# Retention of two layers by chunks with a carried state, on operands that the projections write in time order

**Profiler page.** How to read it: one execution, slowest core, us unless ns; L and a number is a source line. 1 busy time by engine, 2 the same in 40 slices (tenths; PEclk the granted TensorE clock), 3 DMA queues, 4 the chain that set the end, 5 groups by cost and what they waited for, 6 DMA issues and landing times.

```text
span 2532.0 us, 38420 instructions
## 1 busy us (share of the span) xinstructions
PE 2272.2 (90%) x13176; PEld 1834.2 (72%) x13176; DVE 1629.7 (64%) x2344; ACT 1344.8 (53%) x1843; POOL 803.9 (32%) x622
## 2 busy tenths in 40 slices
PE   3899998999589999999973999989959999999994
PEld 1888996764377777777752889967547777777773
DVE  2433325673578888888868424256458888888885
ACT  2221125631178878878853212255127887887883
POOL 2210004330044444444435200052014444444441
PEclk6999999999689999999996999999969999999997
DMA  7355312211489999999943462222269999999983
GB/s 283 119 193 197 109 51 82 86 51 50 193 302 353 359 353 344 354 355 348 356 154 131 163 209 90 67 82 85 92 248 340 335 349 354 340 347 345 343 324 122
DMA packets 114126, 573.51 MB, mean 227 GB/s; under 512 B 23409, under 2 KB 24433, under 8 KB 90993
## 3 DMA queue, kind: packets, MB, share of 16 engines
q1 hardware_dynamic: 94448, 551.18, 59.0%
q0 software_dynamic: 19584, 21.03, 2.4%
HBM read 576.32 MB, written 44.56 MB: 245 GB/s over the span
## 4 chain that ended last, share of the span: by engine, by line
PE 76%; DVE 7%; issue 7%; ACT 4%; DMA 3%; POOL 2%; POOLq 1%; SPq 0%; DVEq 0%; ACTq 0%
PE PS L1099 35%; PE PS L906 20%; PE PS L1027 4%; PE PS L1008 3%; ACT w_hi L1352 3%; PE PS L1126 2%; PE PS L842 2%; PE PS L995 2%; PE PS L937 2%; PE PS L952 1%; PE PS L969 1%; PE PS L1080 1%; DVE arena L1886 1%; DVE arena L1556 1%; PE PS L1021 1%
## 5 line engine op out<-in xcount | busy, mean ns | idle before, releaser
L1856 DVE TENSOR_TENSOR w_lo<-arena,w_hi 128x1024 fp32r<-128x1024 f32 x640 | 827.4, 1326 | 132.5 <-ACT w_hi L1352 113.4
L1352 ACT ACTIVATE w_hi<-arena 128x1024 fp32r<-128x1024 f32 x768 | 800.6, 1062 | 118.6 <-PE PS L1099 111.8
L906 PE MATMUL PS<-wc_hi,h_hi 128*128 128x256 f32 x1408 | 411.5, 292 | 26.5 <-DVE h_lo L1564 21.4
L813 POOL TENSOR_TENSOR w_lo<-arena,w_hi 128x1024 fp32r<-128x1024 f32 x128 | 351.4, 2745 | 202.1 <-ACT w_hi L1352 202.1
L906 PE MATMUL PS<-wc_lo,h_hi 128*128 128x256 f32 x1408 | 403.1, 286 | 0.0
L906 PE MATMUL PS<-wc_hi,h_lo 128*128 128x256 f32 x1408 | 403.0, 286 | 0.0
L1099 PE MATMUL PS<-w_lo,x_hi 128*128 128x512 f32 x1024 | 324.1, 398 | 5.7
L1099 PE MATMUL PS<-w_hi,x_hi 128*128 128x512 f32 x1024 | 317.1, 391 | 4.3 <-ACT w_hi L1352 4.3
L906 PEld LDWEIGHTS PS<-wc_hi,h_hi 128*128 128x128 f32 x1408 | 274.9, 195 | 61.5 <-issue 61.5
L1099 PE MATMUL PS<-w_hi,x_lo 128*128 128x512 f32 x1024 | 316.4, 390 | 0.0
L906 PEld LDWEIGHTS PS<-wc_hi,h_lo 128*128 128x128 f32 x1408 | 275.2, 195 | 0.0
(11 more groups left out here) (176 smaller groups left out, 3112.5 us busy)
## 6 DMA issues: line engine op xcount, KB each, us to landing
arena<-in_exp_w_gate SPq DMA_DIRECT2D x64, 2048.0 KB, 8.7
arena<-in_exp_w_up SPq DMA_DIRECT2D x64, 2048.0 KB, 8.1
arena<-in_exp_w_down SPq DMA_DIRECT2D x64, 2048.0 KB, 8.2
arena<-in_w_in SPq DMA_DIRECT2D x64, 512.0 KB, 3.3
arena<-in_ada_w SPq DMA_DIRECT2D x20, 1024.0 KB, 4.9
bc<-in_ada_w SPq DMA_DIRECT2D x20, 1024.0 KB, 4.9
arena<-y_d SPq DMA_DIRECT2D x20, 512.0 KB, 8.1
arena<-in_ada_w SPq DMA_DIRECT2D x4, 2048.0 KB, 14.6
```

The lines of the kernel that those rows point to most:

```text
L813: pool.tensor_tensor(w_lo[u % 3][:, :, :], raw(s, u), w_hi[u % 3][:, :, :].bitcast(F32), ALU.subtract).then_inc(S(l, "wlo_pool"), 1)
L906: mm = pe.matmul(bank[:, tile * HC:(tile + 1) * HC], x[:, kk, t * P:(t + 1) * P], y[w % 3][:, k, :], start=(kk == 0 and i == 0 and tile == 0),
L1352: act_e.activation(w_hi[u % 3][:, :, :], raw(s, u), ACT.Copy).then_inc(S(l, "whi_ready"), 1)
L1856: dve.tensor_tensor(dst, src, hi.bitcast(F32), ALU.subtract).then_inc(S(l, ready), 1)
```

**Starting point.**

- device time, median of 3: 2531.95 us (2531.5 to 2533.55)
- profiled execution, its own time: 2533.99 us
- its span: 2532.0 us
- mean granted TensorE clock: 0.947
- PE busy: 2272.2 us (90%)
- DVE busy: 1629.7 us (64%)
- ACT busy: 1344.8 us (53%)
- POOL busy: 803.9 us (32%)
- layer 0 retention products, first to last head normalised: 470 to 562 us
- layer 1 retention products, first to last value product: 1712 to 1777 us

**Reference program.**

```python
def _retention_chunkwise(q, k, v, log_g, s0):     # C = RET_CHUNK = 128
    ...
    intra = jnp.where(diff >= 0, jnp.exp(jnp.maximum(diff, 0.0)[None] * log_g[:, None, None]), 0.0)
    q_dec = jnp.exp((pos[:, None] + 1.0) * log_g[None, :])[None, :, :, None]
    k_dec = jnp.exp((C - 1.0 - pos)[:, None] * log_g[None, :])[None, :, :, None]
    c_dec = jnp.exp(C * log_g)[None, :, None, None]
    ...
    def step(s, blk):
        qb, kb, vb = blk
        scores = jnp.einsum('bihd,bjhd->bhij', qb, kb) * intra
        o = jnp.einsum('bhij,bjhe->bihe', scores, vb) + jnp.einsum('bihd,bhde->bihe', qb, s) * q_dec
        s = s * c_dec + jnp.einsum('bjhd,bjhe->bhde', kb * k_dec, vb)
        return s, o
    ...

def _bidir_retention(q, k, v, g_f, g_b, log_g, s_f, s_b):
    o_f = _retention_chunkwise(q, k, v, log_g[0], s_f)
    o_b = flip(_retention_chunkwise(flip(q), flip(k), flip(v), log_g[1], s_b))   # shortened
    return _head_norm(o_f) * silu(g_f) + _head_norm(o_b) * silu(g_b)             # shortened
```

**Patch.** Scores are made only within a chunk of 128 tokens in time order (four products of 128 x 128 a head, two more for the context). What comes from earlier chunks goes through a carried state per direction: keys are transposed and scaled by a decay per row (ScalarE), multiplied with the values (TensorE, five products a direction), and summed into states with a decay per chunk (VectorE). An output tile is then two products: the weighted scores with the values, and queries scaled by a decay (GpSimd for the forward direction, VectorE for the backward one) with the state. Decays are made once a layer at the end of attention, for a chunk only, so the large distance tables are no longer loaded. Outputs are copied to SBUF by ScalarE before their statistics; ScalarE normalises (before: VectorE) and GpSimd gates.

For the chunks, values and gates are projected for tokens in time order by reading the transposed activations with a stride of four as the stationary operand; rotated queries and keys are put into time order when they are copied out of PSUM. The transposed activations are themselves written in a permuted order within a tile by two copies instead of one. The output's transposes are put back in column order when copied, and each copy writes into all four latent tiles.

```diff
@@ projections, TensorE
+                                by_time = w // 4 >= 5 and t < LAT
+                                at = slice(t, SEQ, LAT) if by_time else slice(t * P, (t + 1) * P)
+                                mm = pe.matmul(bank[:, tile * HC:(tile + 1) * HC], x[:, kk, at],
-                                mm = pe.matmul(bank[:, tile * HC:(tile + 1) * HC], x[:, kk, t * P:(t + 1) * P],
                                                y[w % 3][:, k, :], start=(kk == 0 and i == 0 and tile == 0),
@@ front, ScalarE (VectorE's low part is split in the same way)
-                    act_e.activation(h_hi[:, 4 * half:4 * half + 4, t * P:(t + 1) * P],
-                                     PS[6 + half][:, :].rearrange("p (a b) -> p a b", a=4), ACT.Copy)\
-                        .then_inc(S(l, "hT_ready"), 1)
+                    for out, src in h_columns(h_hi, t, half):
+                        i = act_e.activation(out, src, ACT.Copy)
+                    i.then_inc(S(l, "hT_ready"), 1)
@@ end of attention, ScalarE
+                link(act_e.activation(key_dec, key_log, ACT.Exp, bias=lnscale))
+                link(act_e.activation(chunk_dec, chunk_log, ACT.Exp))
+                for r in range(RH):
+                    lgs = [decay[:, (l * 2 + d) * RH + r:(l * 2 + d) * RH + r + 1] for d in range(2)]
+                    for d in range(2):
+                        act_e.activation(in_tile(pair_dec[:, r, d, :]), by_row(row_delta[:, d, :]), ACT.Exp,
+                                         bias=lnscale, scale=lgs[d])
+                    act_e.activation(in_tile(query_dec[:, r, 0, :]), by_row(row_count), ACT.Exp, bias=lgs[0], scale=lgs[0])
+                    last = act_e.activation(in_tile(query_dec[:, r, 1, :]), by_row(row_count), ACT.Exp,
+                                            bias=chunk_log[:, RH + r:RH + r + 1], scale=minus_log[:, r:r + 1])
+                last.then_inc(S(l, "dec_ready"), 1)
                 meet(act_e, "act_e")
@@ retention, TensorE (the loop before goes)
+                def scores_and_keys(h):
+                    if h >= 1:
+                        pe.wait_ge(S(l, "w_mult"), 3 * h)
+                    for i in range(LAT):
+                        c = slice(i * P, (i + 1) * P)
+                        mm = pe.matmul(LAT_S[:, c], kbT[:, h, c], qbT[:, h, c], start=True, stop=True)
+                    mm.then_inc(S(l, "sc_done"), 1)
+                    for i in range(LAT):
+                        c = slice(i * P, (i + 1) * P)
+                        mm = pe.transpose(LAT_K[:, c], kbT[:, h, c], ident[:, :])
+                    mm.then_inc(S(l, "sc_done"), 1)
...
+                def key_values(h):
+                    pe.wait_ge(S(l, "kr_ready"), h + 1)
...
+                    for d, order in enumerate(((4, 5, 0, 1, 2), (5, 4, 3, 2, 1))):
+                        for n, t in enumerate(order):
+                            bank, at = (KV[d], n) if n < 4 else (KV[2], d)
+                            mm = pe.matmul(bank[:, at * P:(at + 1) * P], K_at[:, d, n, :],
+                                           vb[:, t, h * RD:(h + 1) * RD], start=True, stop=True)
+                    mm.then_inc(S(l, "kv_done"), 1)
+                def outputs(h):
+                    pe.wait_ge(S(l, "w_mult"), 3 * h + 3)
+                    pe.wait_ge(S(l, "qf_ready"), h + 1)
+                    pe.wait_ge(S(l, "s_ready"), h + 1)
...
+                            pe.matmul(o, W_at[h % 2][:, d, i, :], v[:, i, :], start=True, stop=False)
+                            state = (i if d == 0 else LAT - 1 - i) + 1
+                            mm = pe.matmul(o, Q_at[h % 2][:, d, i, :], S_at[:, d, state, :], start=False, stop=True)
+                        mm.then_inc(S(l, "o_done"), 1)
...
+                scores_and_keys(0)
+                key_values(0)
+                for h in range(RH):
+                    if h + 1 < RH:
+                        scores_and_keys(h + 1)
+                    outputs(h)
+                    if h + 1 < RH:
+                        key_values(h + 1)
@@ retention, VectorE
+                def states(h):
+                    dve.wait_ge(S(l, "kv_done"), h + 1)
+                    if h >= 1:
+                        dve.wait_ge(S(l, "o_done"), parts * h)
+                    for n in range(5):
+                        for d in range(2):
+                            new = PS[3 + d][:, n * P:(n + 1) * P] if n < 4 else PS[1][:, d * P:(d + 1) * P]
+                            if n == 0:
+                                i = dve.tensor_copy(S_at[:, d, 0, :], new)
+                            else:
+                                dec = chunk_dec[:, d * RH + h:d * RH + h + 1]
+                                i = dve.scalar_tensor_tensor(S_at[:, d, n, :], S_at[:, d, n - 1, :], dec, new,
+                                                             ALU.mult, ALU.add)
+                        if n < 4:
+                            link(i)
+                    i.then_inc(S(l, "s_ready"), 1)
...
+                weights_and_queries(0)
+                states(0)
+                for h in range(RH):
+                    if h + 1 < RH:
+                        weights_and_queries(h + 1)
+                    if h >= 1:
+                        head_shift(h - 1)
+                    if h + 1 < RH:
+                        states(h + 1)
+                    head_stats(h)
+                head_shift(RH - 1)
@@ retention, ScalarE
+                key_rows(0)
+                for h in range(RH):
+                    if h + 1 < RH:
+                        key_rows(h + 1)
+                    if h >= 1:
+                        normalise(h - 1)
+                    evac_outputs(h)
+                normalise(RH - 1)
@@ output product, TensorE
-                            pe.wait_ge(S(l, "mt_evac"), t + 1)
+                            pe.wait_ge(S(l, "mt_evac"), max(LAT, t + 1))
```

More of the change, by code:

```diff
@@ L127, in build @@
         rinv = cut(NT * NAH)
[L128 to L131, removed]
+        mv = cut(12 * 2)
+        hvar = cut(12)
+        hrstd = cut(12)
+        hshift = cut(12)
+        row_at = cut(2)
+        key_dec = cut(2 * RH)
+        chunk_dec = cut(2 * RH)
         wgt = cut(2 * NT)
@@ L202, in build @@
         mix = hTf[:, 4 * TOK:8 * TOK].rearrange("p (a b) -> p a b", a=NT)
-        delta = [area(36 * K, (3, 2, SEQ)), area(0, (3, 2, SEQ))]
-        dec = [area(12 * K + i * 512, (512,)) for i in range(4)]
-        Wd = [area(20 * K + i * D, (2, SEQ)) for i in range(3)]
+        W_at = [area(i * 6 * K, (2, NT, P)) for i in range(2)]
+        K_at = area(16 * K, (2, 5, P))
+        Q_at = [area(21 * K + i * 5 * K, (2, 5, P)) for i in range(2)]
+        S_at = area(31 * K, (2, 5, P))
+        pair_dec = area(36 * K, (RH, 2, P))
+        query_dec = area(40 * K, (RH, 2, P))
+        row_delta = area(44 * K, (2, P))
+        row_count = area(45 * K, (P,))
+        bnst = area(45 * K + P, (12 * 6,))
+        minus_log = area(45 * K + 208, (RH,))
+        key_log = area(45 * K + 216, (2 * RH,))
+        chunk_log = area(45 * K + 224, (2 * RH,))
+        o_lat = [area(46 * K, (2, LAT, P)), bc[3][:, :].rearrange("p (a b c) -> p a b c", a=2, b=LAT)]
+        o_ctx = [area(50 * K, (2, 2, P)), area(132 * K, (2, 2, P))]
         mix_gate = [area(52 * K + i * D, (D,)) for i in range(2)]
         wo0 = area(60 * K, (KD, CH))
-        dctx = area(32 * K, (2, 2, CTX))
-        ofb = [area(48 * K + i * 512, (512,)) for i in range(2)]
         mixT = area(QB, (4, TOK))
@@ L316, in build @@
         SEMS = {(None, n): sem(n) for n in NAMES if n not in KEPT}
-        SEMS.update({(l, n): sem(f"{n}_{l}") for l in range(DEPTH) for n in KEPT})
+        SEMS.update({(l, n): sem(f"{n}_{l}") for l in range(DEPTH) for n in KEPT
+                     if l < DEPTH - 1 or n not in ("next_in", "y_in4", "y_in5")})
         met = sem("met")
@@ L440, in v_rows @@
             return va[:, vt, :] if vt < NT else va_shift[:, vt - NT, :]
[L442 to L472, removed]
+        def with_ctx(l):
+            return l < DEPTH - 1
@@ new lines, in h_columns @@
+        def h_columns(dst, t, half):
+            out = dst[:, 4 * half:4 * half + 4, t * P:(t + 1) * P]
+            src = PS[6 + half][:, :]
+            if t >= LAT:
+                return [(out.rearrange("p a (c r) -> p a r c", r=2), src.rearrange("p (a r c) -> p a r c", a=4, r=2))]
+            out = out.rearrange("p a (c r i) -> p r a c i", r=2, i=LAT)
+            src = src.rearrange("p (a c i r) -> p r a c i", a=4, i=LAT, r=2)
+            return [(out[:, r], src[:, r]) for r in range(2)]
@@ new lines, in row_columns @@
+        def row_columns(dst, c, p, half):
+            heads = slice(2 * half, 2 * half + 2)
+            out = dst[:, heads, 2 * p * P:(2 * p + 2) * P]
+            src = PS[6][:, :]
+            if c == 1 or c == 0 and 2 * p < LAT:
+                out = out.rearrange("p a (c i r) -> p r a c i", i=LAT, r=2)
```

(222 more changed lines are left out.)

103 lines of the change are left out of this document (52 added, 51 removed).

**Predicted.** The prediction took TensorE to bound retention before, and the other engines, VectorE at 10 and 8 us a head, after. Minus 48 us in retention plus 24 given back made 2508 us, range 2490 to 2532.

**Outcome.** Run time went up by 4.8%.

The changed kernel takes 2653.13 us (median of 4 runs, 2651.37 to 2655.1) against 2531.72 us for the kernel before in the same runs: a ratio of 1.0476, 95% interval 1.0463 to 1.0489. It is slower by about 121 us. The profiled execution has a span of 2649.6 us, against 2532.0 us. TensorE is busy for 2347.2 us, 75 us more, although it has fewer instructions (12824 matmul records against 13176).

A forecast was written before the change was run, and what follows sets the result against it.

The forecast's parts named there:

- the sum: Whole kernel: minus 48 us from retention in two layers, plus 24 given back, so 2508 us.
- the strongest way to the other side: Value and gate projections' stride-four stationary operand loads slower, or retention gaps lower TensorE's clock; either about 2560 us; slower overall 0.11.
- TensorE stops being the limit in retention: Retention: TensorE falls to about 9 us a head from 18 in layer 0, 7 from 16 in layer 1.
- Retention gains 26 us in layer 0 and 22 in layer 1: Retention: layer 0 takes 66 us instead of 92; layer 1 reaches its output product after 43 instead of 65.
- the prologue: Start of retention: transposes, scaled keys and states before the heads, 10 us.
- The tail: End of layer 0's retention: 14 us; in layer 1 the output product's attention half, 13.73 us, hides it.
- four heads of 10 and of 8: Retention heads: VectorE estimated at 10 us a head in layer 0 and 8 in layer 1.
- The gaps lower the TensorE clock: Retention: gaps drop TensorE's clock to its lower level, giving about 2560 us; slower overall had 0.11.
- The decays at the end of attention give back 9 us a layer: End of attention, ScalarE: 18 Exp calls of 128 columns or less, each near 0.49 us, 9 us a layer.
- The output product waits for four transposed tiles, 2 us a layer: Output product: it waits for all four transposed tiles, giving back 2 us a layer.
- The split copies of the front, 2 us together: Front: the split copies cost perhaps 2 us together.

**Why the prediction was wrong.**

The prediction said 2508 us, 24 us faster, and gave faster a chance of 0.84. The kernel became 121 us slower.

**The main cause, which the sum left out.** The change makes values and gates in time order by reading the transposed activations, the stationary operand, with a stride of four float32 columns. Every element then lies in another 16 bytes. The load of 128 columns lasts 329 ns by its record where it lasted 192, and the products run at half pace: 24 of them take 5.61 us where they took 2.88. That is 1152 products in two layers, in a stretch where TensorE is never idle, so each slower load is on the path: 1152 / 24 x 2.73 = 131 us. With that read made contiguous and all else of the change kept, the kernel took 2522.17 us; the kernel before with only this read strided took 2658.08; the changed kernel with a stride of two in place of four took 2521.08. The failed step is the sum's silence on the strided read: the sum took these loads at the old price, a term of nothing for which it gave no reason, and the prediction named the stride only as the strongest way to the other side.

**The size of that way.** The prediction put a slower strided load at about 2560 us in all, some 50 us over its forecast. The load alone was worth 131 us, and the kernel took 2653. The row to work from was there: in the kernel before, 24 products of the projections take 2.88 us, and TensorE has no gap between them. The strided groups can be counted (12 of 32 weight steps, two tile pairs, two layers: 48). If a slower load doubles the time of a group, that is 48 x 2.88 = 138 us. Whether it does could not be read from the kernel before; what it costs if it does could.

**TensorE stops being the limit in retention: right.** In layer 1's retention it is busy for 36.6 of 53 us, where it had been for 64.6 of 66. In layer 0 it waits 8.2 us for the end of attention, then 12.5 us for VectorE and ScalarE within the heads, and 5.0 more for ScalarE's last copy before the output product.

**Retention gains 26 us in layer 0 and 22 in layer 1: right in sign, too large.** Measured by stage: 16 and 12. In layer 0 the last normalised head released the loads behind it 74 us after the start (540.21 to 614.61), where 66 were forecast; layer 1 reached its output product after 53, where 43 were forecast. The mis-sized term is the prologue, forecast at 10 us: VectorE began the first head's statistics 22.5 us after the start in layer 0 (at 562.74) and 21.9 us after it in layer 1. In the order of the program VectorE first makes the weights and states of two heads, which the 10 us did not cover. The tail after the start of the last head's statistics took 14.6 us in layer 0, and 14 were forecast. Between prologue and tail lie three turns of the heads, 37.3 us in layer 0 and 30.8 in layer 1, where the forecast had four heads of 10 and of 8. A turn is longer than the 10 us of VectorE's work a head, because the work of a head is a ring of waits over several engines. One turn in the chain of waits of the changed kernel, layer 0:

```profile
575.12 2.43 DVE arena L1994 x12
577.55 0.02 issue
577.58 0.92 DVE small L1999 x12
578.50 0.02 issue
578.52 0.03 DVE small L2001
578.55 0.56 issue
579.12 1.28 DVE arena L1952 x2
580.39 0.73 DVE arena L1957
581.12 0.67 DVE arena L1963 x2
581.79 1.05 DVE small L2006
582.84 0.03 issue
582.86 0.06 ACT bc L1454
582.92 0.34 issue
583.26 2.78 ACT bc L1454 x7
586.04 1.54 ACT arena L1454 x4
587.58 0.49 ACT arena L1446
588.07 0.02 issue
588.09 2.43 DVE arena L1994 x12
```

VectorE takes the statistics of one head (L1994, L1999), then the weights of the head after next in program order (L1952 to L1963), and only then the small shift (L2006) that ScalarE's twelve normalising calls wait for; ScalarE puts those twelve ahead of copying out the next head's outputs (L1446), which VectorE's next statistics wait for. GpSimd's power stands between statistics and shift: in this turn it runs beside VectorE's weights, in the next one its 2.29 us are in the chain. This turn is 13.0 us, and three are 37.3 (562.74 to 600.00), with neither engine near full: VectorE is busy for 41.4 of 77 us, ScalarE for 35.9. The cause of the turn's length is read from the trace and not shown by a run; no kernel with another order was run. The views of the stages give the busy times (start and end, us, then busy us of TensorE, its weight loads, VectorE, ScalarE and GpSimd, granted clock, share of DMA, GB/s; retention of layer 0, then of layer 1):

```profile
540.00:617.00 77.00, 59.40 (x359) 48.69 (x360) 41.38 (x167) 35.94 (x101) 37.84 (x34) 0.88 0.21 73
...
1838.00:1891.00 53.00, 36.57 (x264) 34.90 (x264) 31.00 (x109) 24.72 (x73) 20.13 (x14) 0.85 0.22 74
```

The kernel before had 1.00 in both stages. **The gaps lower the TensorE clock: named as a way to the other side, and it did happen**, in short pieces: a granted clock of 0.51, the lower level of 1.2 GHz in nearly all of it, from 540 to 545 us, just after the wait at the end of attention, and 0.78 from 585 to 605. It did not turn the result, as the two stages are shorter than before with it; what it cost was not measured by itself.

**The decays at the end of attention give back 9 us a layer: right in kind, somewhat too large.** The attention stages are 6.5 and 7.0 us longer. The 16 calls for the pairs and queries take about 0.5 us each as single records, 0.41 in a row, and run on ScalarE after VectorE has made their exponents:

```profile
L1407 ACT ACTIVATE arena<-arena,small 128x128 f32<-128x128 f32 x8 | 3.7, 507 | 0.0
```

**The output product waits for four transposed tiles, 2 us a layer:** in layer 0 nothing shows of it behind the loads for the second norm; in layer 1 the stretch is 4.1 us longer, of which 2.9 is the attention half of the product, 16.68 us instead of 13.73 at a lower clock (0.86 from 1891 to 1911 us), and about 1 us lies between it and the next part of the product, where the wait for the four tiles stands. **The split copies of the front, 2 us together:** the stages in which they stand differ by -1.4 and +0.9 us in all, so nothing larger hides there.

So the rest of the change is worth 2522.17 against 2532.07, or -10 us, where the prediction had -24. By stage, retention gave 28 us where 48 were forecast, and about 18 were given back where 24 were. Had the strided read been free, the kernel would have been faster by about 0.4%, as the run with the contiguous read (0.42% under the kernel before) shows.

**What to carry to other kernels.**

Before a layout change puts a step into an operand of a matmul, ask how many elements of it fall into 16 bytes: for float32 a step of two was free on the stationary operand, and a step of four halved the pace on either operand. And price each unknown on the stretch it touches, not on the one that the change is about: count its instructions there, and where TensorE has no gaps, multiply by the whole lengthening. Where several engines are about equally loaded, follow the ring of waits through one turn and through the prologue; the busy time of the busiest engine is only a lower bound.

**What the runs showed of the hardware.**

By the records, a stationary operand of 128 x 128 in 4-byte elements loads in 192 ns when contiguous, 194 at a step of 8 bytes and 329 at a step of 16. The products with 256 columns then follow each other every 0.120, 0.120 and 0.234 us. With a contiguous stationary operand and a moving one of 256 columns at a step of 16 bytes it is 0.233 us, with loads of 202 ns beside it. As rates, the strided load takes 1.83 ns a column and the strided moving operand 0.91 (0.234 us over 128, 0.233 over 256): the moving side also falls to about half its pace here, but it is not as slow by column as the load.

GpSimd's power of 128x12 took 2.28 us where 128x8 had taken 1.65, and VectorE's small add-and-multiply on 128x12 that it waits for took 0.55 us on average in layer 0 and 0.85 in layer 1, where the one on 128x8 before had taken 0.17. What lengthens the latter was not tested.
